# Bringing the last residual to token order: TensorE transposes replaced by 32 by 32 block transposes on VectorE and sixteen on-chip DMAs

## Chip, cores, metric

One core of one Trainium2 chip. The metric is the device time of one execution in microseconds (us).

## What is computed

A two-layer encoder trunk on 512 tokens of width 1024, in float32. Each layer has a mixer and a gated convolutional feed-forward part, both wrapped in RMS norms. What matters here is the end of the second layer:

```python
def rms_norm(x, g):
    y = xf * lax.rsqrt(jnp.mean(xf * xf, axis=-1, keepdims=True) + RMS_EPS) * g
    ...
def conv_ffn(h, w_up, conv_w, conv_b, w_down):
    u = causal_dwconv(h @ w_up, conv_w, conv_b)
    g, val = u[..., :D_FF], u[..., D_FF:]
    return (jax.nn.gelu(g, approximate=True) * val) @ w_down
...
        h = rms_norm(x, norm_ffn_pre[layer])
        f = conv_ffn(h, ffn_w_up[layer], ffn_conv_w[layer], ffn_conv_b[layer], ffn_w_down[layer])
        x = x + rms_norm(f, norm_ffn_post[layer])
```

`D_FF` is 2816. The last line, for layer 1, adds the residual x to the normed output of the down-projection; its result is the output, with tokens as rows.

## The kernel before

Activations are kept with channels on the partitions: `x` is [128, 8, 512], eight tiles of 128 channels by 512 tokens. Every product is made of three matmuls (`three`, L1649 to L1653): each float32 operand is split into a rounded high part and a low remainder, and high x high, high x low and low x high are summed. ScalarE rounds each loaded weight tile (`split_hi`, L707) and VectorE subtracts (`split_lo`, L1103); the low part overwrites the loaded tile.

Weights come in units. SP loads unit u (`load`, L499) into one of three slots, after the unit that last used the slot is done (`slot_free`). TensorE waits at each unit for its low part (`unit_ready`, semaphore `w_lo_done`).

The last down-projection, `last_down`, is written once for each engine and produces tokens on the partitions. It has two halves of 512 output columns. Each half has six units along the 22 k tiles of the hidden width, `WIDE_K` = (0,4), (4,8), (8,12), (12,16), (16,20), (20,22), so five units of four k tiles and one of two. In half 0 a unit runs over four token tiles (`wide_part`), 12 matmuls per k tile. In half 1 the first four units do so too; the last two are run together, token tile by token tile, so that one token tile after the other is done.

The order on each engine is its program's order:

- SP: the load of unit 0, 1, ... 11, each after the unit three before it is done; then the stores of the output.
- TensorE: after each of the first four units of half 0, `turn_x` (L2077) transposes two channel tiles of `x`, four 128x128 blocks each, into two PSUM banks (L2083), against the identity.
- ScalarE: in half 0, for each unit, `split_hi` of the unit two later, then (first four units) two copies of those banks into `x_tok` (L1003). After the six, `token_squares` (L987) of half 0. Then half 1 likewise.
- VectorE: in half 0, `split_lo` of units 2 to 7; then `token_gains(0, t)` for four token tiles, which multiplies the PSUM result by the gain into `m_tok` (L1497); then half 1: `split_lo` of units 8 to 11, and `token_gains(1, t)`, which ends each token tile with the reciprocal of the root and `m_tok * r + x_tok` (L1507).
- TensorE waits for all eight copies (`xtok_copied`) before half 1, as half 1 uses the two banks.

`x_tok` lies in the space of the normed activations' low part (`hx_lo`), which nobody reads in this stage.

Of the kernel before, what the change touches and what calls it, by code (L numbers as in the profile page):

```python
# [13 lines left out]
F32 = mybir.dt.float32  # L14
F32R = mybir.dt.float32r
# [137 lines left out]
def build(nc, io, out):  # L153
# [29 lines left out]
    for s in range(RING):  # L183
        w_lo.append(at(f"w_lo{s}", [P, UK, 2, P], F32R, where[0]))
        w_raw.append(place(f"w_raw{s}", [P, UK, 2, P], F32))
        w_hi.append(place(f"w_hi{s}", [P, UK, 2, P], F32R))
        where[0] += SLOT_PAD
    x = place("x", [P, DT, T], F32)

    m_at = where[0]  # L190
# [80 lines left out]
    gate_w = at("gate_w", [P, 2, LT, P], F32, tables_at)  # L271
    ang, turns, angc = (at(n, [P, T], F32, big0 + (24 + i) * T * 4) for i, n in enumerate(("ang", "turns", "angc")))
    for layer in range(2):
        x_at = big0 + (1 + layer) * DT * T * 4
        w_lo.append(at(f"w_lo_x{layer}", [P, UK, 2, P], F32R, x_at))
        w_raw.append(at(f"w_raw_x{layer}", [P, UK, 2, P], F32, x_at))
        w_hi.append(at(f"w_hi_x{layer}", [P, UK, 2, P], F32R, x_at + DT * T * 4))
    shifted = []
    for s in range(RING):
        a = base + s * (2 * UK * 2 * P * 4 + SLOT_PAD) + SHIFT  # L280
# [33 lines left out]
    probT = [inbig(f"probT{b}", [P, 8, P], F32) for b in range(2)]  # L314

    m_tok = at("m_tok", [P, TT, D], F32, m_at)
    x_tok = at("x_tok", [P, TT, D], F32, m_at + TT * D * 4)
    last_gain = at("last_gain", [P, D], F32, tables_at)

    ps = es.enter_context(nc.psum_tensor("ps", [P, 8 * T], F32))  # L320
# [61 lines left out]
    def sb_set(h):  # L382
# [37 lines left out]
    k_copied, sinkm_done = sem("k_copied"), sem("sinkm_done")  # L420
    s_mm, smax_done, negm_done, p_done, ex_done, sw_step, pn_done, pt_mm, pt_copied, o_mm = (sem(n) for n in (
        "s_mm", "smax_done", "negm_done", "p_done", "ex_done", "sw_step", "pn_done", "pt_mm", "pt_copied", "o_mm"))
    last_gain_in, xtok_mm, xtok_copied, mtok_mm, mtok_sq, mtok_done = (sem(n) for n in (
        "last_gain_in", "xtok_mm", "xtok_copied", "mtok_mm", "mtok_sq", "mtok_done"))
    tok_sum, tok_std, tok_rms, out_done, stored = (sem(n) for n in ("tok_sum", "tok_std", "tok_rms", "out_done", "stored"))


# [62 lines left out]
    def _(sp_):  # L490
# [56 lines left out]
        for layer in range(2):  # L547
            if layer == 1:

                def swap_halves(i):  # L550

                    for b in range(2):
                        sp_.wait_ge(rope_raw, 2 * i + b + 1)
                        for a in range(4):
                            c = a ^ 1
                            sp_.dma_start(rsw[i % 2][b][32 * a:32 * a + 32, :], rp[i % 2][b][32 * c:32 * c + 32, :]).then_inc(rope_sw[i % 2][b], 16)

                for j, c0 in enumerate((D, 0, D + KV * HD, 256)):
                    load_cols(U_QKV + j, w_qkv, c0)
                swap_halves(0)  # L560
                swap_halves(1)
                load_cols(U_QKV + 4, w_qkv, 512)
                load_cols(U_QKV + 5, w_qkv, 768)

                sp_.wait_ge(rope_done, 4)
                for kv in range(KV):
                    a, b = kv % 2, 1 - kv % 2
                    sp_.dma_start(kk[HD * b:HD * b + HD, kv, :], kk[HD * a:HD * a + HD, kv, :]).then_inc(k_copied, 16)

                sp_.wait_ge(v_raw, 4)  # L570
                sp_.dma_start(v1s[0:64, 1:TT, :], v1[64:128, 0:TT - 1, :]).then_inc(v_shift, 16)
                sp_.dma_start(v1s[64:128, 1:TT, :], v1[0:64, 1:TT, :]).then_inc(v_shift, 16)

                for i in (2, 3, 4):
                    swap_halves(i)
                    load_cols(U_OUT[1] + i - 2, io["odd_w_o"], 256 * (i - 2))

                sp_.wait_ge(unit_done, U_QKV + N_QKV)
                load_cols(U_LAST_OUT, io["odd_w_o"], 768)
                sp_.wait_ge(rope_done, 12)  # L580
                sp_.dma_start(last_gain[:], io["norm_ffn_post"][1:2, :].broadcast_to([P, D])).then_inc(last_gain_in, 16)

            if layer == 0:
                for j in range(N_OUT):
                    if U_OUT[0] + j == U_OUT_END:
                        sp_.wait_ge(unit_done, N_IN)
                    load_cols(U_OUT[0] + j, io["even_w_out"], 256 * j)

            w_up = io["ffn_w_up"][layer]

            def load_up(u, j, i=None):
                slot_free(u, i, RING)
                load(u, w_up[bass.ds(j, 1)].rearrange("a p k b n -> p (a k) b n"))

            if layer == 0:
                sp_.wait_ge(av_mm, PAIRS)
            else:
                sp_.wait_ge(o_mm, SW_STEPS)
            for j in range(4):
                load_up(U_UP[layer] + j, j)  # L600
            with sp_.Fori(0, 6) as i:
                for j in range(RING):
                    load_up(U_UP[layer] + 4 + j, i * RING + (4 + j), i)

            if layer == 1:
                w_down = io["ffn_w_down_1"]
                for half in range(2):
                    for c, (k0, k1) in enumerate(WIDE_K):
                        u = U_DOWN[1] + len(WIDE_K) * half + c
                        slot_free(u)  # L610
                        load(u, w_down[half, :, k0:k1], wide(w_raw[buffer(u)])[:, 0:k1 - k0])
                continue
            w_down = io["ffn_w_down_0"]
            def load_down(u, c, i, per=0):
                k0, k1 = DOWN_K[c]
                slot_free(u, i if per else None, per)
                column = bass.ds(i, 1) if per else slice(i, i + 1)
                load(u, w_down[column, :, k0:k1].rearrange("a p k n -> p (a k) n"), whole(buffer(u), k1 - k0))

            with sp_.Fori(0, 3) as i:  # L620
                for c in range(len(DOWN_K)):
                    load_down(U_DOWN[0] + c, c, i, RING)
            for c in range(len(DOWN_K)):
                load_down(U_DOWN[0] + 9 + c, c, 3)
# [76 lines left out]
    def _(act):  # L701
# [287 lines left out]
        def last_down():  # L989

            n = len(WIDE_K)
            for half in range(2):
                for c in range(n):
                    v = U_DOWN[1] + n * half + c + 2
                    if v < N_UNITS:
                        k0, k1 = WIDE_K[(c + 2) % n]
                        split_hi(v, 2 * (k1 - k0))
                    if half == 1 and c == n - 1:
                        act.preload_act_table_set("sqrt_and_others")
                    if half == 0 and c < 4:  # L1000
                        for i in (2 * c, 2 * c + 1):
                            act.wait_ge(xtok_mm, i + 1)
                            act.activation(x_tok[:, :, P * i:P * i + P], bank(turn_bank(i)).rearrange("p (t c) -> p t c", c=P),  # L1003
                                           ACT.Copy).then_inc(xtok_copied, 1)
                for t in range(TT):
                    token_squares(half, t)
                    if half == 1:
                        act.wait_ge(tok_sum, t + 1)
                        act.activation(std[:, t:t + 1], narrow[:, t, 4:5], ACT.Sqrt, scale=1.0 / D, bias=eps).then_inc(tok_std, 1)
# [88 lines left out]
    def _(dve):  # L1098
# [390 lines left out]
        def token_gains(half, t):  # L1489

            if half == t == 0:
                dve.wait_ge(last_gain_in, 16)
            dve.wait_ge(mtok_sq, TT * half + t + 1)
            if half == 1:
                dve.tensor_tensor(narrow[:, t, 4:5], narrow[:, t, 0:1], narrow[:, t, 1:2], ALU.add).then_inc(tok_sum, 1)
# [5 lines left out]
            dve.reciprocal(rcol[:, t:t + 1], std[:, t:t + 1]).then_inc(tok_rms, 1)  # L1501
            dve.wait_ge(tok_rms, t + 1)
            dve.wait_ge(mtok_done, TT + t + 1)
            dve.wait_ge(xtok_copied, DT)
            for h in range(2):
                part = slice(h * D // 2, (h + 1) * D // 2)
                dve.scalar_tensor_tensor(out=m_tok[:, t, part], in0=m_tok[:, t, part], scalar=rcol[:, t:t + 1],  # L1507
# [2 lines left out]
        def last_down():  # L1510

            n = len(WIDE_K)
            for half in range(2):
                for c in range(n):
                    v = U_DOWN[1] + n * half + c + 2
                    if v < N_UNITS:
                        k0, k1 = WIDE_K[(c + 2) % n]
                        split_lo(v, 2 * (k1 - k0))
                for t in range(TT):
                    token_gains(half, t)  # L1520

# [126 lines left out]
    def _(pe):  # L1648
# [425 lines left out]
                             r_hi[:, k - k0], r_lo[:, k - k0], k == 0, k == FT - 1)  # L2074
            return last

        def turn_x(c):  # L2077

            for i in (2 * c, 2 * c + 1):
                if i >= 2:  # L2080
                    pe.wait_ge(xtok_copied, i - 1)
                for t in range(TT):
                    last = pe.transpose(bank(turn_bank(i))[:, P * t:P * t + P], x[:, i, P * t:P * t + P], ident)  # L2083
                last.then_inc(xtok_mm, 1)

        def last_down():

            g_end = group_of(U_DOWN[1])
# [2 lines left out]
            for c in range(n):  # L2091
# [4 lines left out]
                    if c == n - 1 and t < TT - 1:  # L2096
                        last.then_inc(mtok_mm, 1)
                last.then_inc(unit_done, 1)
                if c < 4:
                    if c == 0:  # L2100
                        banks_free(g_end + 1)
                    turn_x(c)
            banks_free(g_end + 2)
            pe.wait_ge(xtok_copied, DT)
            for c in range(WIDE_TAIL):
                unit_ready(U_DOWN[1] + n + c)
                for t in range(TT):
# [200 lines left out]
```

## Time and profile before

| | before |
|---|---|
| median of 3 runs | 1085.07 us (1084.81 to 1085.59) |
| the profiled execution, device time | 1085.26 us |
| its span, first to last instruction | 1083.5 us |
| mean granted TensorE clock | 0.999 |
| TensorE busy | 1074.3 us, 99% |
| VectorE busy | 688.2 us, 64% |
| ScalarE busy | 478.2 us, 44% |
| DMA packets, bytes | 23206, 105.61 MB |

The span is what the trace covers; the device time is 1.8 us longer. TensorE's busy time counts pipelined matmuls, whose records overlap: the distance from one start to the next is what one costs. The down-projection of layer 1 takes about the last 130 us.

### The profile page before, as it was taken

Reading aid. Unit: us, or ns where it says so; the run is one execution under the profiler, and the core shown is the slowest. Engines: PE = TensorE matmul, PEld = TensorE weight load, DVE = VectorE, ACT = ScalarE, POOL = GpSimd, SP = SyncE. Lnnn points to the kernel's source line nnn. Section 1 sums busy time; section 2 is a strip of 40 time slices with the busy share of each in tenths; the row PEclk is TensorE's granted clock in tenths of the full one; section 3 lists DMA queues with packets and bytes.
Section 4 is the critical chain, followed back from the end, with each engine's and each line's share of the span. In section 5 each row is a group of like instructions: output and inputs, shape, how many; then the busy total and the mean of one; then the engine's idle time right before and its main releaser. Section 6 shows DMA issues by size and latency. Waiting matters only on the chain.

```text
span 1083.5 us, 14799 instructions
## 1 busy us (share of the span) xinstructions
PE 1074.3 (99%) x5860; PEld 906.6 (84%) x5860; DVE 688.2 (64%) x925; ACT 478.2 (44%) x691; POOL 59.2 (5%) x55
## 2 busy tenths in 40 slices
PE   9999999999999999999999999999999999999997
PEld 7876889988888888888899877998888888888886
DVE  6784975878767676522257877397867667751323
ACT  6455764645444444312235477464534343432321
POOL 0000002310000000001103000230000000000000
PEclk9999999999999999999999999999999999999999
DMA  7332141122222222232232513312323232321322
GB/s 237 117 117 75 45 153 67 52 79 106 90 103 90 96 97 93 92 107 82 94 118 68 181 59 117 117 40 79 117 78 116 77 116 77 117 78 61 114 97 77
DMA packets 23206, 105.61 MB, mean 97 GB/s; under 512 B 4080, under 2 KB 6896, under 8 KB 12528
## 3 DMA queue, kind: packets, MB, share of 16 engines
q1 hardware_dynamic: 23008, 104.84, 27.9%
q8 instruction: 39, 0.64, 0.2%
q14 instruction: 15, 0.12, 0.0%
q10 hardware_dynamic: 144, 0.01, 0.0%
HBM read 98.15 MB, written 2.10 MB: 93 GB/s over the span
## 4 chain that ended last, share of the span: by engine, by line
PE 93%; DVE 3%; ACT 2%; DMA 1%; issue 1%; SPq 0%; DVEq 0%
PE ps L1651 29%; PE ps L1653 29%; PE ps L1652 29%; PE ps L1835 1%; PE ps L1861 1%; PE ps L1846 1%; DVE ps L1421 1%; PE ps L2132 1%; DVE x L1427 1%; PE ps L2143 1%; DVE hx_lo L1431 1%; PE ps L2159 1%; ACT w_hi_s L707 1%; ACT prob L1056 0%; DVE w_lo_s L1103 0%
## 5 line engine op out<-in xcount | busy, mean ns | idle before, releaser
L1651 PE MATMUL ps<-hx_hi,w_hi 128*128 128x512 f32 x812 | 320.5, 395 | 0.3 <-DVE w_lo L1150 0.3
L1653 PE MATMUL ps<-hx_hi,w_lo 128*128 128x512 f32 x812 | 316.3, 390 | 0.0
L1652 PE MATMUL ps<-hx_lo,w_hi 128*128 128x512 f32 x812 | 316.2, 389 | 0.0
L1103 DVE TENSOR_TENSOR w_lo<-w_raw,w_hi 128x2048 fp32r<-128x2048 f32 (+1 forms) x74 | 167.6, 2265 | 119.5 <-ACT w_hi L707 119.4
L707 ACT ACTIVATE w_hi<-w_raw 128x2048 fp32r<-128x2048 f32 (+1 forms) x76 | 142.2, 1870 | 106.5 <-DMA w_raw<-in_ffn_w_down 90.8
L1651 PEld LDWEIGHTS ps<-hx_hi,w_hi 128*128 128x128 f32 x812 | 152.4, 188 | 37.7 <-issue 6.8
L1653 PEld LDWEIGHTS ps<-hx_hi,w_lo 128*128 128x128 f32 x812 | 152.4, 188 | 31.8
L1652 PEld LDWEIGHTS ps<-hx_lo,w_hi 128*128 128x128 f32 x812 | 152.5, 188 | 31.0 <-issue 0.5
L965 ACT ACTIVATE cg<-ug,vec 128x512 f32<-128x512 f32 x44 | 35.9, 816 | 140.8 <-DVE ug L1467 140.8
L1476 DVE SCALAR_TENSOR_TENSOR cg<-ug,vec,cg 128x511 f32<-128x511 f32 x88 | 65.8, 747 | 20.4 <-ACT cg L965 20.4
L977 ACT ACTIVATE g_hi<-cv 128x512 f32 (+1 forms) x44 | 27.8, 632 | 111.1 <-DVE cv L1485 111.1
L1467 DVE TENSOR_TENSOR ug<-ps,rbc 128x512 f32<-128x512 f32 x44 | 30.3, 690 | 61.4 <-PE ps L1653 61.4
L1651 PE MATMUL ps<-w_hi,g_hi 128*128 128x512 f32 x176 | 68.8, 391 | 0.0
L1653 PE MATMUL ps<-w_hi,g_lo 128*128 128x512 f32 x176 | 68.5, 389 | 0.0
L1652 PE MATMUL ps<-w_lo,g_hi 128*128 128x512 f32 x176 | 68.5, 389 | 0.0
L1476 DVE SCALAR_TENSOR_TENSOR cv<-uv,vec,cv 128x511 f32<-128x511 f32 x88 | 65.8, 747 | 0.0
L1487 DVE TENSOR_TENSOR g_lo<-cv,g_hi 128x512 f32 (+1 forms) x44 | 30.5, 692 | 37.0 <-ACT g_hi L977 37.0
L1651 PE MATMUL ps<-g_hi,w_hi 128*128 128x512 f32 x132 | 51.3, 389 | 0.0
L1652 PE MATMUL ps<-g_lo,w_hi 128*128 128x512 f32 x132 | 51.3, 389 | 0.0
L1653 PE MATMUL ps<-g_hi,w_lo 128*128 128x512 f32 x132 | 51.3, 389 | 0.0
L922 ACT ACTIVATE hx_hi<-x,vec 128x256 fp32r<-128x256 f32 x48 | 24.0, 506 | 34.1 <-DVE x L1427 34.0
L1653 PEld LDWEIGHTS ps<-w_hi,g_lo 128*128 128x128 f32 x176 | 33.0, 188 | 6.9
(260 smaller groups left out, 1878.0 us busy)
## 6 DMA issues: line engine op xcount, KB each, us to landing
w_raw<-in_ffn_w_up SPq DMA_DIRECT2D x40, 1024.0 KB, 4.8
w_raw<-in_ffn_w_down SPq DMA_DIRECT2D x16, 1024.0 KB, 4.9
w_raw<-in_even_w_in SPq DMA_DIRECT2D x6, 1024.0 KB, 4.9
w_raw<-in_even_w_out SPq DMA_DIRECT2D x3, 1024.0 KB, 4.8
w_raw_s<-in_odd_w_qkv SPq DMA_DIRECT2D x3, 1024.0 KB, 4.7
w_raw<-in_odd_w_qkv SPq DMA_DIRECT2D x3, 1024.0 KB, 5.1
w_raw<-in_odd_w_o SPq DMA_DIRECT2D x3, 1024.0 KB, 5.0
rsw<-rp SPq DMA_DIRECT2D x40, 64.0 KB, 2.0
```

Source lines behind the costliest of these rows:

```text
L707: act.activation(w_hi[buffer(u)][:, 0:k], w_raw[buffer(u)][:, 0:k], ACT.Copy).then_inc(w_hi_done, 1)
L922: act.activation(hx_hi[:, i, tokens_of(h)], x[:, i, tokens_of(h)], ACT.Identity, scale=gain(which, layer, i)).then_inc(hx_hi_done, 1)
L965: act.activation(cg[:], ug[:], ACT.Identity, scale=col(ffn_vec(layer, 2, j)), bias=col(ffn_vec(layer, 3, j))).then_inc(center, 1)
L977: act.activation(tile_(g_hi, j), cv[:], ACT.Copy).then_inc(g_hi_done, 1)
L1103: dve.tensor_tensor(w_lo[s][:, 0:k], w_raw[s][:, 0:k], w_hi[s][:, 0:k], ALU.subtract).then_inc(w_lo_done, 1)
L1421: dve.scalar_tensor_tensor(out=bank(6 + h)[:, HALF:T], in0=m[:, i, tokens_of(h)], scalar=gain(*post, i), in1=bank(6 + h)[:, 0:HALF], op0=A ...
L1467: dve.tensor_tensor(halves(ug[:]), out_tile(u, b0, 0), halves(rbc[:]), ALU.mult).then_inc(scaled, 1)
L1476: dve.scalar_tensor_tensor(out=dst[:, s:], in0=src[:, 0:T - s], scalar=col(ffn_vec(layer, 2 - s, j + FT * b)), in1=dst[:, s:], op0=ALU.mul ...
L1487: dve.tensor_tensor(tile_(g_lo, j), cv[:], tile_(g_hi, j), ALU.subtract).then_inc(g_ready, 1)
L1651: pe.matmul(dst, s_hi, r_hi, start=first, stop=False)
L1652: pe.matmul(dst, s_hi, r_lo, start=False, stop=False)
L1653: return pe.matmul(dst, s_lo, r_hi, start=False, stop=last)
```

## The change

The residual is turned in two steps without TensorE and ScalarE.

- VectorE: in half 0, after `split_lo` of the first two units of the loop (units 2 and 3), four transposes each, one for each channel tile of `x`. Each turns every 32 by 32 block of a [128, 512] tile within its group of 32 partitions, into `x_turn` [128, 4096], which lies where `x_tok` was.
- SP: `move_x(a, b)` copies 32 partitions of `x_turn` to 32 partitions of `x_tok`, as 32 runs of 32 floats (128 bytes) on each partition on both sides: 16 DMAs, one for each pair of a source and a destination group, 128 KB each. They go out in pairs after the loads of units 3, 4, ... 10 of the stage. The first waits until all eight transposes are done (`x_turned`).
- `x_tok` now lies over `x` itself.
- VectorE waits for all sixteen DMAs (`x_tok_in` at 256) in the first `token_gains`, half 0 and token tile 0. The wait for the copies in each `token_gains` of half 1 is gone.
- TensorE: `turn_x` and its waits are gone; `banks_free(g_end + 1)`, which stood in the first unit, moves ahead of half 1. ScalarE: its eight copies are gone.

```diff
+    x_at = where[0]
     x = place("x", [P, DT, T], F32)
...
-    x_tok = at("x_tok", [P, TT, D], F32, m_at + TT * D * 4)
+    x_tok = at("x_tok", [P, TT, D], F32, x_at)
+    x_turn = at("x_turn", [P, TT * D], F32, m_at + TT * D * 4)
...
             if layer == 1:
+                def move_x(a, b):
+
+                    if a == b == 0:
+                        sp_.wait_ge(x_turned, DT)
+                    src = x_turn[32 * a:32 * a + 32].rearrange("p (r b j) -> p b r j", b=4, j=32)[:, b]
+                    dst = x_tok[32 * b:32 * b + 32].rearrange("p t (k a j) -> p a (t k) j", a=4, j=32)[:, a]
+                    sp_.dma_start(dst, src).then_inc(x_tok_in, 16)
+
                 w_down = io["ffn_w_down_1"]
                 for half in range(2):
                     for c, (k0, k1) in enumerate(WIDE_K):
                         u = U_DOWN[1] + len(WIDE_K) * half + c
                         slot_free(u)
                         load(u, w_down[half, :, k0:k1], wide(w_raw[buffer(u)])[:, 0:k1 - k0])
+                        n = u - U_DOWN[1] - 3
+                        if 0 <= n < 8:
+                            move_x(n // 2, 2 * (n % 2))
+                            move_x(n // 2, 2 * (n % 2) + 1)
                 continue
...
-                    if half == 0 and c < 4:
-                        for i in (2 * c, 2 * c + 1):
-                            act.wait_ge(xtok_mm, i + 1)
-                            act.activation(x_tok[:, :, P * i:P * i + P], bank(turn_bank(i)).rearrange("p (t c) -> p t c", c=P),
-                                           ACT.Copy).then_inc(xtok_copied, 1)
...
             if half == t == 0:
                 dve.wait_ge(last_gain_in, 16)
+                dve.wait_ge(x_tok_in, 256)
             dve.wait_ge(mtok_sq, TT * half + t + 1)
...
-            dve.wait_ge(xtok_copied, DT)
...
+                    if half == 0 and c < 2:
+                        for k in range(4 * c, 4 * c + 4):
+                            dve.transpose(x_turn[:].rearrange("p (t k c) -> p k t c", t=TT, k=DT)[:, k],
+                                          x[:, k, :].rearrange("p (t c) -> p t c", t=TT)).then_inc(x_turned, 1)
...
-        def turn_x(c):
-
-            for i in (2 * c, 2 * c + 1):
-                if i >= 2:
-                    pe.wait_ge(xtok_copied, i - 1)
-                for t in range(TT):
-                    last = pe.transpose(bank(turn_bank(i))[:, P * t:P * t + P], x[:, i, P * t:P * t + P], ident)
-                last.then_inc(xtok_mm, 1)
...
-                if c < 4:
-                    if c == 0:
-                        banks_free(g_end + 1)
-                    turn_x(c)
+            banks_free(g_end + 1)
             banks_free(g_end + 2)
-            pe.wait_ge(xtok_copied, DT)
```

## Rows read from the trace of the kernel before

**Rows 1.** The page: busy time, share and instructions; the chain's shares by engine.
```profile
PE 1074.3 (99%) x5860; PEld 906.6 (84%) x5860; DVE 688.2 (64%) x925; ACT 478.2 (44%) x691; POOL 59.2 (5%) x55
...
PE 93%; DVE 3%; ACT 2%; DMA 1%; issue 1%; SPq 0%; DVEq 0%
```

**Rows 2.** Chain of waits, 940 to 1084: start us, us, what.
```profile
965.56 0.87 PE ps L2083 x8
...
977.35 0.87 PE ps L2083 x8
...
989.12 0.88 PE ps L2083 x8
...
1000.93 0.87 PE ps L2083 x8
```

**Rows 3.** Timeline of SP's queue: start us, us, engine, line, out<-in; narrow windows.
```profile
965.59 0.33 SPq L499 DMA_DIRECT2D w_raw<-in_ffn_w_down  x1
...
977.38 0.33 SPq L499 DMA_DIRECT2D w_raw<-in_ffn_w_down  x1
...
1029.05 0.33 SPq L499 DMA_DIRECT2D w_raw<-in_ffn_w_down  x1
...
1039.93 0.33 SPq L499 DMA_DIRECT2D w_raw<-in_ffn_w_down  x1
...
1050.81 0.33 SPq L499 DMA_DIRECT2D w_raw<-in_ffn_w_down  x1
```

**Rows 4.** Groups by line, 935 to 1084: busy us, mean ns, idle before.
```profile
L1003 ACT ACTIVATE x_tok<-ps 128x512 f32<-128x512 f32 x8 | 4.3, 595 | 20.3 <-PE ps L2083 20.3
L2083 PE MATMUL ps<-const,x 128*128 128x128 f32 x32 | 4.1, 272 | 0.0
...
L1485 DVE TENSOR_TENSOR cv<-cg,cv 128x512 f32<-128x512 f32 x3 | 2.1, 686 | 0.0
```

**Rows 5.** Timeline of VectorE, 954 to 1084.
```profile
972.43 2.29 DVE L1103 TENSOR_TENSOR w_lo<-w_raw,w_hi 128x2048 fp32r<-128x2048 f32 x1 [5.76 <-ACT w_hi L707]
984.23 2.29 DVE L1103 TENSOR_TENSOR w_lo<-w_raw,w_hi 128x2048 fp32r<-128x2048 f32 x1 [9.50 <-ACT w_hi L707]
...
1021.73 2.48 DVE L1497 TENSOR_TENSOR m_tok<-ps,last_gain 128x512 f32<-128x512 f32 x4
1024.93 2.29 DVE L1103 TENSOR_TENSOR w_lo<-w_raw,w_hi 128x2048 fp32r<-128x2048 f32 x1 [0.72 <-ACT w_hi L707]
```

**Rows 6.** DMA traffic from 20 to 21: packets; queue, kind: packets, MB, share.
```profile
DMA packets 609, 0.16 MB, mean 164 GB/s; under 512 B 606, under 2 KB 606, under 8 KB 608
...
q1 hardware_dynamic: 608, 0.15, 105.5%
```

**Rows 7.** DMA traffic from 1039 to 1046, one load: queue; KB, us to landing.
```profile
q1 hardware_dynamic: 144, 1.05, 40.9%
...
w_raw<-in_ffn_w_down SPq DMA_DIRECT2D x1, 1024.0 KB, 4.9
```

**Rows 8.** DMA traffic from 0 to 4: ScalarE's queue and its one issue.
```profile
q10 hardware_dynamic: 144, 0.01, 2.4%
...
vec<-in_vectors ACTq DMA_DIRECT2D x1, 8.0 KB, 3.0
```

**Rows 9.** Issues by tile, gate_w and rsw: ns min/median/max on the queue.
```profile
L538 SPq DMA_DIRECT2D gate_w<-in_lru_w_a x2: 626/687/748, 13.1 to 13.8; - x2
L538 SPq DMA_DIRECT2D gate_w<-in_lru_w_x x2: 616/1180/1745, 14.5 to 15.2; - x2
...
L556 SPq DMA_DIRECT2D rsw<-rp x40: 507/591/1497, 587.5 to 656.8; - x40
```

**Rows 10.** Windows at the end: PE, PEld, DVE, ACT, POOL busy, granted clock, DMA.
```profile
1080.00:1081.00 1.00, 0.00 (x0) 0.00 (x0) 1.00 (x2) 0.00 (x0) 0.00 (x0) 1.00 0.00 0
1081.00:1082.00 1.00, 0.00 (x0) 0.00 (x0) 0.01 (x1) 0.00 (x0) 0.00 (x0) 0.59 0.81 301
1082.00:1083.50 1.50, 0.00 (x0) 0.00 (x0) 0.00 (x0) 0.00 (x0) 0.00 (x0) 0.50 0.40 149
```

**Rows 11.** Timeline of TensorE at the end.
```profile
1077.13 0.39 PE L1651 MATMUL ps<-w_hi,g_hi 128*128 128x512 f32 x1
1077.36 0.39 PE L1652 MATMUL ps<-w_lo,g_hi 128*128 128x512 f32 x1
1077.59 0.39 PE L1653 MATMUL ps<-w_hi,g_lo 128*128 128x512 f32 x1
```

More of the change, by code:

```diff
@@ L273, in build @@
     for layer in range(2):
[L274 to L277, printed above, removed]
+        own_at = big0 + (1 + layer) * DT * T * 4
+        w_lo.append(at(f"w_lo_x{layer}", [P, UK, 2, P], F32R, own_at))
+        w_raw.append(at(f"w_raw_x{layer}", [P, UK, 2, P], F32, own_at))
+        w_hi.append(at(f"w_hi_x{layer}", [P, UK, 2, P], F32R, own_at + DT * T * 4))
     shifted = []
@@ L422, in build @@
         "s_mm", "smax_done", "negm_done", "p_done", "ex_done", "sw_step", "pn_done", "pt_mm", "pt_copied", "o_mm"))
-    last_gain_in, xtok_mm, xtok_copied, mtok_mm, mtok_sq, mtok_done = (sem(n) for n in (
-        "last_gain_in", "xtok_mm", "xtok_copied", "mtok_mm", "mtok_sq", "mtok_done"))
+    last_gain_in, x_turned, x_tok_in, mtok_mm, mtok_sq, mtok_done = (sem(n) for n in (
+        "last_gain_in", "x_turned", "x_tok_in", "mtok_mm", "mtok_sq", "mtok_done"))
     tok_sum, tok_std, tok_rms, out_done, stored = (sem(n) for n in ("tok_sum", "tok_std", "tok_rms", "out_done", "stored"))
```

## The prediction

> **What bounds the kernel now.** The profile's page comes first: TensorE is busy for 99% of the span and is 93% of the chain that ended last, VectorE 64% and ScalarE 44% [rows 1]. So anything taken from TensorE's instruction stream is time, and anything that makes it wait is time too; work on the other engines is free until a matmul waits for it. Then the chain of waits over the last stage: it runs through matmuls only, and four stretches of eight transposes stand in it [rows 2]. Then the queue of transfers, VectorE's timeline and the matmul cadence around the change, to see what each engine had to spare and in which order it does things.
>
> Number the down-projection's weight units 0 to 11 (six per half of the columns). Unit n is loaded when unit n-3 is done (three slots), rounded by ScalarE (L707), subtracted by VectorE (L1103) and then multiplied. A unit of four k tiles lasts 10.88 us: the loads of units 9, 10 and 11 go out at 1029.05, 1039.93 and 1050.81, each at the end of units 6, 7 and 8 [rows 3].
>
> **What is removed.** 32 transposes of 128x128. In the chain each stretch of eight takes 0.87 or 0.88 us; 0.87 + 0.87 + 0.88 + 0.87 = 3.5 us, all on the path [rows 2]. The page's mean of 272 ns for one is pipelined length and would overstate it. ScalarE's eight copies (595 ns each, 4.8 us) lie in its idle time; it even waits 20.3 us for those transposes [rows 4]. They give back nothing. So -3.5 us.
>
> **What is added beside other work.** VectorE gets eight transposes of 128x512. No such row exists; the nearest is a 128x512 two-input operation at 686 ns [rows 4]. I take 0.7 us each, with 0.55 and 1.4 as bounds. The first four follow the subtraction of unit 2 and the last four that of unit 3, which ends at 972.43 + 2.29 = 974.7; then VectorE was idle for 9.5 us [rows 5]. The turned residual is complete at 974.7 + 2.8 = 977.5 (at most 980.3). SP waits for that ahead of the first pair of block DMAs, and the load of unit 4 is queued behind. That load would go out at 977.38 - 0.87 = 976.5; its weights were ready 984.23 + 2.29 - 977.38 = 9.1 us after issue [rows 3, 5]. TensorE wants unit 4 at the end of unit 3, three units of 10.88 after the end of unit 0 at 965.59, that is 998.2 [rows 3]. So this load can go out as late as 989.1: 11.6 us after 977.5, for a pair of issues that I price below at some 4 us. Hidden. If a pair took over 11.6 us, TensorE would wait here first.
>
> **The sixteen DMAs.** Each moves 32 partitions by 32 runs of 128 bytes: 1024 small packets, 128 KB; a pair is 2048. The nearest stretch is the setup, where packets of 256 bytes are nearly alone: 608 packets in 1 us, at 164 GB/s [rows 6]; a whole load of 1 MB in large packets keeps the engines busy for 40.9% of 7 us = 2.9 us [rows 7]. By that a pair keeps the engines busy for 2048 / 608 = 3.4 us. The other bound is packets of 64 bytes on ScalarE's queue: 144 of them took 2.4% of 16 engines over 4 us = 1.54 us of engine time, 10.7 ns each, so 2048 / 16 x 10.7 ns = 1.4 us [rows 8]. 128 bytes lie between; I take 3 us, as neither row has SBUF as its source. SP's own time: 256 packets took it 0.62 to 1.75 us to issue, 32 packets within SBUF 0.51 to 1.50 us [rows 9]. The usual value for 1024 is unknown; I take about 2 us each, inside the transfer's own time. Per unit of 10.88 us this is 4.9 us of load plus 3 us of pair, so no backlog builds up.
>
> The Trainium skill, in "DMA: Bandwidth & Descriptors", Specifications, says that a transfer reaches line rate only from 512 bytes up, which speaks against 128-byte runs. If a run of 128 bytes costs what 512 bytes cost, a pair costs what 1 MB costs (my estimate), 2.9 us, and the sum is as below. The trace agrees in kind: 164 GB/s at 256 bytes.
>
> **The wait that decides.** In L1489 token_gains VectorE now waits, at half 0 and tile 0, for all sixteen DMAs. The diff issues pairs after the loads of units 3 to 10. The last pair therefore stands behind the load of unit 10, and that load waits for the end of unit 7. Behind VectorE's wait are queued the four multiplications of half 0 and then the subtraction for unit 8. TensorE needs just that after unit 7. Before, these ran at 1021.73 and 1024.93, 15 us ahead of need [rows 5]. Now the order is a chain: unit 7 done, load 10, last pair, four multiplications, subtraction 8, unit 8. Its pieces:
> - Unit 7 ends at 1039.93 - 3.5 = 1036.4 [rows 2, 3].
> - From there to the landing of the last pair: a 1 MB load lands 4.9 us after its issue [rows 7], and the pair's 3 us come behind it on the same engines, with 0.5 us for its own completion: 8.4 us. Bounds: 6.3 us (pair at 1.4 us, fully overlapped completion), 14 us (pair at 9 us).
> - Four multiplications, 2.48 us, then one subtraction, 2.29 us: 4.77 us [rows 5].
> TensorE stands still for 8.4 + 4.8 = 13.2 us (11.1 to 18.8).
>
> **The clock.** At the end of the kernel the last matmul ends at 1078; the granted clock is 1.00 up to 1081, 0.59 in the next us and 0.50 after [rows 10]. A stall of 13 us outlasts that, so TensorE comes back at the lower level, 1.2 GHz, where a matmul takes twice its 0.227 us from start to start [rows 11]. No row shows a restart, so the price lies between nothing and a loss of one weight row's twelve matmuls, 2.7 us, or somewhat over; I take 2.0 us. By the Trainium skill, "TensorE: Matmul & The Clock Gate", Part 1, sustained work brings the higher level back soon; no run here shows it yet.
>
> After the stall the rest is unchanged: from the start of unit 8 to the end, 1083.5 - 1039.9 = 43.6 us. The load of unit 11 follows unit 8 and has as much slack as before.
>
> **Sum.** 1083.5 - 3.5 + 13.2 + 2.0 = 1095.2 us of span. The profiled run took 1085.26 us, 1.8 more than its span, so 1097.0; that run lies 0.2 us above the median of the three, which leaves 1097 after rounding.
>
> **Rivals.**
> A. Slower by far: the small packets cost SP as much as the worst issue seen. 1.745 us for 256 packets is 7 us for 1024, 14 us a pair [rows 9]. It decides from about 10.5 us a pair, where SP no longer keeps up with a unit of 10.88 us. Then eight pairs and the seven loads between run back to back from 977.5: 8 x 14 + 7 x 0.33 = 114 us, to 1092; landing 1, VectorE 4.8, rest 43.6: span 1141, time 1143. For it: those rows are the only ones with small pieces. Against: that one issue stood behind a full queue, and the other three took 0.62 to 0.75 us. The Trainium skill, "VectorE: DVE Perf Modes", The three transpose paths, says that an ordinary strided copy used as a transpose is 19 times slower than the hardware path; here the inner 32 elements are contiguous on both sides, so I do not expect it to hold. Chance 0.10.
> B. Faster: the wait in token_gains ends before VectorE must turn to unit 8, by 1036.4 - 4.8 = 1031.6. Then nothing is late and only the -3.5 us stay: 1081.6. It needs the count of 256 to be met before the last pair is issued, or pairs issued earlier than the loads beside them. Sixteen DMAs of 16 make exactly 256 and SP issues in order, so the text of the diff speaks against it. Chance 0.04.
> C. The wait is real but far shorter: the last pair lands with the load (5 us) and no clock is lost: 1083.5 - 3.5 + 9.8 + 1.8 = 1091.6. For it: the transfer is small in bytes (256 KB a pair). Chance 0.08.
>
> **Chances and range.** The forecast of 1097, with its own span of 1092 (lower bounds: 11.1 of stall, about 0.5 of clock, 1093.4, less 1 us) to 1105 (18.8 of stall and 2.7 of clock give 1103.3), holds 0.78. The range takes part of C and part of what lies between the forecast and A: 1091 to 1107. A measurement of this kernel tells changes over 0.2%, 2.2 us. Faster 0.04, within 0.2% 0.02 (a wait that costs just what the transposes gave), slower 0.94.
>
> **What would show it.** Right: in the waits of the new profile TensorE (L1651) has one long wait of 11 to 19 us on VectorE's L1103, near 1036; VectorE has a wait of some 20 us on the DMA of the residual before its first L1497; L2083 and L1003 are gone; the granted clock dips to 0.5 after about 1039 and recovers after the restart. The load of unit 10 goes out near 1036.4, the block issues right behind it. Wrong: no wait of TensorE there (B); TensorE waits already at units 4 and 6, with SP never idle (A); a pair that lands more than 14 us after its load's issue; or a clock that stays low for long after the restart.

## The result, and the profile after

| | before | after |
|---|---|---|
| median | 1085.01 us (1084.81 to 1085.59, 4 runs) | 1095.28 us (1094.36 to 1096.58, 4 runs) |
| ratio, 95% interval | | 1.0095 [1.0082, 1.0108] |
| span of the profiled run | 1083.5 us | 1093.7 us |
| mean granted TensorE clock | 0.999 | 0.994 |

The change makes the kernel slower by 0.95%, 10.3 us. The forecast was 1097.0 us in a range of 1091 to 1107.

The chain that ended last, as the views of the changed kernel give it for the stretch from 1015 to 1060 (start us, us, what), has most of the story. Before, it went from matmul to matmul here, as the same view's shares by line say:

```profile
by line: PE ps L1652 33.8%; PE ps L1651 33.3%; PE ps L1653 33.1%
```

Now:

```profile
1036.04 0.24 PE ps L1666
1036.30 0.33 SPq L501
1036.67 0.59 SPq L614
1037.31 5.56 DMA x_tok<-x_turn
1042.95 2.48 DVE m_tok L1507 x4
1045.43 2.21 DVE w_lo L1112
1047.69 0.80 PE ps L1664
1048.48 0.43 PE ps L1665
...
1052.32 0.30 PE ps L1665
1052.63 0.23 PE ps L1666
```

Read it downwards: TensorE ends unit 7, SP sends the load of unit 10 (L501), then the last pair of block DMAs (L614); their landing lets VectorE do the four multiplications (L1507) and the subtraction for unit 8 (L1112), and only then TensorE goes on, at first with 0.43 us for a matmul in place of 0.23. From the load's issue at 1036.30 to the landing it is 1042.95 - 1036.30 = 6.65 us; with VectorE's part, 1047.69 - 1036.30 = 11.4 us.

The list of who waited for whom, from 950 to 1094 (us in total, times, longest), shows the two new waits:

```profile
DVE m_tok L1507 <- DMA x_tok<-x_turn: 24.1, 1, 24.1
...
PE ps L1664 <- DVE w_lo L1112: 11.4, 1, 11.4
```

VectorE's 24.1 us take away the lead that it had had over TensorE: before, its multiplications ran at 1021.73 [rows 5]; now they start at 1042.95. VectorE's timeline after, with the transposes in it:

```profile
966.58 2.49 DVE L1530 STREAM_TRANSPOSE x_turn<-x 128x512 f32<-128x512 f32 x4
...
974.50 2.48 DVE L1530 STREAM_TRANSPOSE x_turn<-x 128x512 f32<-128x512 f32 x4
...
1016.52 2.29 DVE L1112 TENSOR_TENSOR w_lo<-w_raw,w_hi 128x2048 fp32r<-128x2048 f32 x1 [8.41 <-ACT w_hi L721]
1042.95 2.48 DVE L1507 TENSOR_TENSOR m_tok<-ps,last_gain 128x512 f32<-128x512 f32 x4 [24.14 <-DMA x_tok<-x_turn]
1045.35 6.68 DVE L1112 TENSOR_TENSOR w_lo<-w_raw,w_hi 128x2048 fp32r<-128x2048 f32 x3
```

After the wait three subtractions stand in one row: those of units 8, 9 and 10. The first two had been held up behind the wait; TensorE wanted unit 8's. SP's queue, which answers to [rows 3]:

```profile
977.01 1.38 SPq L614 DMA_DIRECT2D x_tok<-x_turn  x2
978.44 0.68 SPq L501 DMA_DIRECT2D w_raw<-in_ffn_w_down  x1
...
1025.42 0.33 SPq L501 DMA_DIRECT2D w_raw<-in_ffn_w_down  x1
1025.79 1.30 SPq L614 DMA_DIRECT2D x_tok<-x_turn  x2
1036.30 0.33 SPq L501 DMA_DIRECT2D w_raw<-in_ffn_w_down  x1
1036.67 1.30 SPq L614 DMA_DIRECT2D x_tok<-x_turn  x2
1061.06 0.33 SPq L501 DMA_DIRECT2D w_raw<-in_ffn_w_down  x1
```

The load of unit 10 goes out at 1036.30 in place of 1039.93: 3.6 us earlier, which is what the transposes had cost up to there. The load of unit 11 goes out 10.2 us later than before; the loss is made between these two issues. The windows of the stall (columns: length; PE, PEld, DVE, ACT, POOL busy; granted clock; DMA share, GB/s):

```profile
1036.00:1038.00 2.00, 0.27 (x2) 0.00 (x0) 0.00 (x0) 0.00 (x0) 0.00 (x0) 1.00 0.46 74
1038.00:1040.00 2.00, 0.00 (x0) 0.00 (x0) 0.00 (x0) 0.00 (x0) 0.00 (x0) 0.67 0.84 319
1040.00:1042.00 2.00, 0.00 (x0) 0.00 (x0) 0.00 (x0) 0.23 (x1) 0.00 (x0) 0.50 1.13 253
...
1050.00:1052.00 2.00, 2.00 (x6) 1.61 (x5) 2.00 (x1) 0.00 (x0) 0.00 (x0) 0.50 0.00 0
1052.00:1054.00 2.00, 2.00 (x9) 1.61 (x9) 0.04 (x1) 0.00 (x0) 0.00 (x0) 0.91 0.00 0
1054.00:1056.00 2.00, 2.00 (x11) 1.65 (x10) 0.00 (x0) 0.00 (x0) 0.00 (x0) 1.00 0.00 0
```

TensorE stands still, the granted clock goes from 1.00 to 0.50 (2.4 to 1.2 GHz), and it is back at 1.00 after a few us of matmuls. TensorE's timeline has the first matmul after the stall and the thirteenth:

```profile
1047.69 0.80 PE L1664 MATMUL ps<-w_hi,g_hi 128*128 128x512 f32 x1 [11.42 <-DVE w_lo L1112]
...
1052.70 0.39 PE L1664 MATMUL ps<-w_hi,g_hi 128*128 128x512 f32 x1
```

The sum of the profiled runs closes: the twelve matmuls from 1047.69 to 1052.70 took 5.0 us where 12 x 0.227 = 2.7 us is usual. That is 2.3 us more, nearly all of it the clock's (the run with TensorE kept busy, below, puts the clock at 2.1 us), and -3.5 + 11.4 + 2.3 = +10.2 = 1093.7 - 1083.5.

### The profile page after: what moved, and what is told of

Same layout as the page of the kernel before. It is cut to its first block, busy times and chain, and to the rows that moved or that the text cites. A ratio compares the mean times of both kernels' runs of the same rounds, so it can differ in the third digit from the quotient of the medians.

```text
span 1093.7 us, 14751 instructions
## 1 busy us (share of the span) xinstructions
PE 1071.9 (98%) x5828; PEld 903.4 (83%) x5828; DVE 693.3 (63%) x933; ACT 474.1 (43%) x683; POOL 59.1 (5%) x55
## 4 chain that ended last, share of the span: by engine, by line
PE 91%; DVE 4%; ACT 2%; DMA 1%; issue 1%; SPq 1%; DVEq 0%; ACTq 0%
PE ps L1664 29%; PE ps L1665 28%; PE ps L1666 28%; PE ps L1848 1%; PE ps L1874 1%; DVE ps L1430 1%; PE ps L1859 1%; DVE x L1436 1%; DVE w_lo_s L1112 1%; DVE hx_lo L1440 1%; PE ps L2132 1%; PE ps L2143 1%; DMA x_tok<-x_turn 1%; PE ps L2159 1%; DMA w_raw<-in_even_w_in 0%
## 5 line engine op out<-in xcount | busy, mean ns | idle before, releaser
L1112 DVE TENSOR_TENSOR w_lo<-w_raw,w_hi 128x2048 fp32r<-128x2048 f32 (+1 forms) x74 | 167.5, 2266 | 100.7 <-ACT w_hi L721 100.6
L1664 PE MATMUL ps<-w_hi,g_hi 128*128 128x512 f32 x176 | 69.6, 395 | 11.4 <-DVE w_lo L1112 11.4
L1664 PEld LDWEIGHTS ps<-w_hi,g_hi 128*128 128x128 f32 x176 | 33.6, 191 | 18.9 <-DVE w_lo L1112 11.8
```

The lines of the kernel that those rows point to most:

```text
L1112: dve.tensor_tensor(w_lo[s][:, 0:k], w_raw[s][:, 0:k], w_hi[s][:, 0:k], ALU.subtract).then_inc(w_lo_done, 1)
L1664: pe.matmul(dst, s_hi, r_hi, start=first, stop=False)
```

## The experiments

Theory: the whole loss, the slower clock after the stall included, comes from where VectorE's wait stands in its order and where the last pair stands in SP's; the DMAs and the block transposes cost nothing themselves. Rival: the small packets, SP's issues or memory contention take part of it.

**The wait moved to where it is needed.**

```diff
             if half == t == 0:
                 dve.wait_ge(last_gain_in, 16)
-                dve.wait_ge(x_tok_in, 256)
...
             dve.wait_ge(mtok_done, TT + t + 1)
+            dve.wait_ge(x_tok_in, 256)
```

> The changed kernel with one line moved: the wait for the sixteen DMAs stands in the last step of half 1, where the wait for ScalarE's copies stood, and no longer in half 0. All DMAs stay where they are. Theory (the place of the wait makes VectorE's subtraction for unit 8 late): no stall of TensorE near 1036, no dip of the clock there, and only the transposes' 3.5 us are gone: 1085.0 - 3.5 = 1081.5 us. Rival (the 16384 small packets or SP's issues delay loads or contend with TensorE for memory): the loss stays with the DMAs, so 1088 to 1095 us, with waits of TensorE or longer distances between matmul starts.

Measured: 1081.43 us (1081.13 to 1082.03, 5 runs) against 1085.05, ratio 0.9965 [0.9951, 0.9979]. The DMAs go out as in the changed kernel, the last pair included; VectorE's timeline has its old order again, and there is no wait for a DMA in it:

```profile
1016.77 2.29 DVE L1112 TENSOR_TENSOR w_lo<-w_raw,w_hi 128x2048 fp32r<-128x2048 f32 x1 [8.44 <-ACT w_hi L721]
1018.98 2.48 DVE L1506 TENSOR_TENSOR m_tok<-ps,last_gain 128x512 f32<-128x512 f32 x4
1022.56 2.29 DVE L1112 TENSOR_TENSOR w_lo<-w_raw,w_hi 128x2048 fp32r<-128x2048 f32 x1 [1.10 <-ACT w_hi L721]
```

One line turns +10.3 us into -3.6 us. This version beats both kernels; so do, by less, the three below that leave the wait in half 0 and issue the DMAs earlier (1081.77, 1082.24 and 1082.93 us), and of these the one in fours is too near to tell apart.

**The price of the turning alone.** The kernel before without transposes and copies; its output leaves out the residual.

```diff
-                    if half == 0 and c < 4:
-                        for i in (2 * c, 2 * c + 1):
-                            act.wait_ge(xtok_mm, i + 1)
-                            act.activation(x_tok[:, :, P * i:P * i + P], bank(turn_bank(i)).rearrange("p (t c) -> p t c", c=P),
-                                           ACT.Copy).then_inc(xtok_copied, 1)
...
-            dve.wait_ge(xtok_copied, DT)
...
-                                         in1=x_tok[:, t, part], op0=ALU.mult, op1=ALU.add).then_inc(out_done, 1)
+                                         in1=m_tok[:, t, part], op0=ALU.mult, op1=ALU.add).then_inc(out_done, 1)
...
-                if c < 4:
-                    if c == 0:
-                        banks_free(g_end + 1)
-                    turn_x(c)
+            banks_free(g_end + 1)
             banks_free(g_end + 2)
-            pe.wait_ge(xtok_copied, DT)
```

> The kernel before with the whole turning of the residual left out: no transposes on TensorE, no copies on ScalarE; the last step adds m_tok instead of the residual, so the output lacks it. It gives the price of the transposes on the path alone. Theory (0.87 us for each of four stretches): 1085.0 - 3.5 = 1081.5 us. A rival that counts 32 records of 272 ns would give 8.7 us, 1076.3. If moving the work to VectorE and the DMAs is free but for the wait, this equals the run with the wait moved within 0.3 us.

Measured: 1081.42 us (1080.95 to 1082.39, 6 runs), ratio 0.9967 [0.9955, 0.998]. The 3.5 us of the chain's four stretches are right, not the 8.7 us of 32 records. And it equals the run with the wait moved to 0.01 us of median: with the wait in its place, eight transposes on VectorE, sixteen issues on SP and 2 MB of 128-byte runs show no cost that these runs can resolve (the interval of each ratio is 2.7 to 3 us wide). That speaks against the rival.

**The DMAs in fours, the wait left alone.**

```diff
-                        if 0 <= n < 8:
-                            move_x(n // 2, 2 * (n % 2))
-                            move_x(n // 2, 2 * (n % 2) + 1)
+                        if 0 <= n < 4:
+                            for b in range(4):
+                                move_x(n, b)
```

> The changed kernel with the wait left in half 0, but the sixteen DMAs issued in fours behind the loads of units 3, 4, 5 and 6. Theory (the wait ends late only because the last pair stands behind the load of unit 10): the last four go out near 998.6 and land by about 1006, VectorE turns to the multiplications near 1018.5, nothing is late: 1081.5 us, as with the wait moved. Rival (a wait of VectorE for DMAs at this place costs in itself, or the packets cost): clearly more, 1085 or above. Four DMAs take SP 2.6 us and the engines some 4 us, so the load of unit 4 goes out about 1.3 us later than in the changed kernel, which its slack hides.

Measured: 1081.77 us (1081.64 to 1083.07, 6 runs), ratio 0.997 [0.9958, 0.9983]. The early wait is harmless once the last DMA no longer stands behind the load of unit 10. So it takes both, the wait's place and the queue's order. SP's issues, expected at 2.6 us for four, went less smoothly: the four groups took 2.85, 6.06, 4.41 and 5.39 us. Here is the second group (SP's queue), in which one issue alone took 4.00 us:

```profile
981.06 1.30 SPq L614 DMA_DIRECT2D x_tok<-x_turn  x2
...
982.41 4.00 SPq L614 DMA_DIRECT2D x_tok<-x_turn  x1
```

They delayed no load past its slack: in this run's list of waits TensorE has none in this stage.

**One pair earlier.** A dose between the two.

```diff
-                        if 0 <= n < 8:
-                            move_x(n // 2, 2 * (n % 2))
-                            move_x(n // 2, 2 * (n % 2) + 1)
+                        if 0 <= n < 7:
+                            for q in ((0, 1) if n == 0 else (n + 1,)):
+                                move_x(q // 2, 2 * (q % 2))
+                                move_x(q // 2, 2 * (q % 2) + 1)
```

> The changed kernel with the pairs one load earlier: two pairs behind the load of unit 3, then one behind each load of units 4 to 9. The wait stays in half 0. Theory (the last pair's landing sets when VectorE goes on): the last pair stands behind the load that goes out at 1025.4, lands 6.65 us later at 1032.1; four multiplications and the subtraction end at 1036.8 to 1036.9; TensorE is done with unit 7 at 1036.3, so a stall of 0.5 us and no dip of the clock: 1082.0 us. One step of a unit, 10.88 us, takes 11.4 + 2.1 - 0.5 = 13 us off the changed kernel. Rival (stall not set by that landing): a time much nearer to 1095 than to 1082.

Measured: 1082.93 us (1081.78 to 1083.38, 10 runs), ratio 0.9978 [0.9969, 0.9988]. The waits and the start of unit 8:

```profile
DVE m_tok L1508 <- DMA x_tok<-x_turn: 13.6, 1, 13.6
...
PE ps L1665 <- DVE w_lo L1113: 0.6, 1, 0.6
```

```profile
1036.10 0.39 PE L1667 MATMUL ps<-w_hi,g_lo 128*128 128x512 f32 x1
1037.12 0.50 PE L1665 MATMUL ps<-w_hi,g_hi 128*128 128x512 f32 x1 [0.63 <-DVE w_lo L1113]
1037.46 0.40 PE L1666 MATMUL ps<-w_lo,g_hi 128*128 128x512 f32 x1
```

Unit 8 starts 1037.12 - 1036.10 - 0.23 = 0.8 us late, where 0.5 was expected. VectorE still waited 13.6 us, and almost none of it reached TensorE: a wait costs only what goes beyond the slack behind it. Taking the last pair one unit of 10.88 us forward took 12.4 us off the median.

**TensorE kept busy through the stall.** Twelve float32 matmuls with zeros, added to the banks of half 1, between unit 7 and unit 8. The trace has each of the twelve as two records.

```diff
+                    if half == 0 and c == 2:
+                        dve.memset(zeros[:], 0.0).then_inc(zeros_set, 1)
...
             for c in range(WIDE_TAIL):
+                if c == 2:
+                    pe.wait_ge(zeros_set, 1)
+                    for i in range(12):
+                        pe.matmul(wide_bank(1, i % TT), zeros[:, 0:P], zeros[:], start=False, stop=False)
                 unit_ready(U_DOWN[1] + n + c)
```

> The changed kernel, but TensorE does twelve matmuls of zeros (float32, 128x512, each some 0.85 us, added to the banks of half 1, which they leave as they are) between unit 7 and the wait for unit 8. This fills about 10.3 us of the stall of 11.4 us. Theory (the stall costs its 11.4 us and then 2.1 us more, as TensorE comes back at 1.2 GHz for its first ten matmuls): unit 8 starts when it did, the clock stays at 1.00, the first matmuls are 0.227 us apart, and the time falls by 2.1 us from 1095.3 to 1093.2. Rival (the slow first matmuls come from something else, such as VectorE's subtractions beside them): no gain, 1095.3.

Measured: 1092.95 us (1092.6 to 1093.75, 5 runs), 2.3 us below the changed kernel; ratio to the kernel before 1.0076 [1.0062, 1.009]. TensorE's timeline, a window of its clock, and the loads of units 10 and 11 on SP's queue:

```profile
1035.31 10.46 PE L2112 MATMUL ps<-zeros 128*128 128x512 f32 x24
1046.93 0.50 PE L1667 MATMUL ps<-w_hi,g_hi 128*128 128x512 f32 x1 [1.16 <-DVE w_lo L1113]
1047.26 0.39 PE L1668 MATMUL ps<-w_lo,g_hi 128*128 128x512 f32 x1
1047.49 0.39 PE L1669 MATMUL ps<-w_hi,g_lo 128*128 128x512 f32 x1
...
1049.79 0.39 PE L1667 MATMUL ps<-w_hi,g_hi 128*128 128x512 f32 x1
```

```profile
1044.00:1048.00 4.00, 2.84 (x10) 1.36 (x9) 4.00 (x4) 0.00 (x0) 0.00 (x0) 1.00 0.00 0
```

```profile
1035.50 0.33 SPq L502 DMA_DIRECT2D w_raw<-in_ffn_w_down  x1
...
1058.14 0.33 SPq L502 DMA_DIRECT2D w_raw<-in_ffn_w_down  x1
```

Everything in this profiled run is 0.8 us earlier from the start of the stage on, so compare distances. Unit 8 starts 1046.93 - 1035.50 = 11.4 us after the load of unit 10 goes out, as in the changed kernel. But its matmuls are 0.23 us apart from the second on, with VectorE's subtractions beside them all the same: the first twelve take 1049.79 - 1046.93 = 2.9 us in place of 5.0. From the load of unit 10 to that of unit 11 it is 22.64 us in place of 24.76, again 2.1 us less. So the slow matmuls in the changed kernel come from the clock, at 2.1 us by the traces; the medians' 2.3 us agree within their spread. The other 11.4 us are the stall.

**All sixteen at once.** The other limit: the slack that the prediction gave the load of unit 4.

```diff
-                        if 0 <= n < 8:
-                            move_x(n // 2, 2 * (n % 2))
-                            move_x(n // 2, 2 * (n % 2) + 1)
+                        if n == 0:
+                            for a in range(4):
+                                for b in range(4):
+                                    move_x(a, b)
```

> The changed kernel with all sixteen DMAs behind the load of unit 3, ahead of the load of unit 4; the wait stays in half 0. It tests the slack that the prediction gave this load: it may go out as late as 989.1. Sixteen issues of 0.65 us put it at 977.0 + 10.4 = 987.5, but its data stand behind 2 MB of small packets (some 0.85 us for each 128 KB, 13.6 us, from 977.8 to 991.4): it lands near 995.0 and its low part is ready near 999.3, where TensorE wants it at 998.2. So a stall of about 1.1 us at unit 4 and none at unit 8: 1082.6 us. Rival (loads overtake or share the engines with the small packets): no stall, 1081.5.

Measured: 1082.24 us (1081.75 to 1083.36, 9 runs), ratio 0.9973 [0.9964, 0.9983]. SP's queue, then the DMA traffic from 975 to 998 in 40 slices, then TensorE:

```profile
976.88 11.70 SPq L614 DMA_DIRECT2D x_tok<-x_turn  x16
```

```profile
GB/s 0 0 0 0 0 70 170 194 189 175 170 178 172 187 180 168 195 177 167 172 181 199 171 174 165 218 206 171 370 442 399 356 385 335 50 28 0 0 0 0
```

```profile
997.25 0.39 PE L1667 MATMUL ps<-w_hi,g_lo 128*128 128x512 f32 x1
998.41 0.50 PE L1665 MATMUL ps<-w_hi,g_hi 128*128 128x512 f32 x1 [0.77 <-DVE w_lo L1113]
```

The issues took 11.7 us (0.73 us each, 10.4 us in all was expected), the small packets moved at some 180 GB/s, and the weights came only after them at some 380. Unit 4 started 998.41 - 997.25 - 0.23 = 0.9 us late, near the 1.1 us expected. So loads do queue behind the block DMAs; in pairs there is room for that.

## Why the prediction was right, step by step

- The transposes' 3.5 us: confirmed by the run without the turning (-3.6 us) and by the load of unit 10 in the changed kernel, 3.6 us earlier.
- VectorE's transposes: 0.67 us each where 0.7 was taken from a two-input operation [rows 4]; hidden, the turned residual was complete at 977.0 (977.5 expected).
- The wait that decides: the mechanism and its place came out as written, its length within the bounds, and two single edits (the wait's place, the queue's order) each remove it.
- Its size was the term most off. From the load's issue to the last landing the prediction had 8.4 us; it was 6.65 us. The pair was taken at 3 us, near the row with 256-byte packets [rows 6]. The sixteen in a row took 0.73 us each, 1.5 us a pair, about what the 64-byte row gave as lower bound (1.4 us) [rows 8]. The forecast could bear a pair priced at twice its cost, as the pair is only 3 of the 13.2 us of the stall. The stall was 11.4 us for 13.2, close to the lower bound of 11.1. VectorE's part was right, 4.7 us for 4.8.
- SP's issue was guessed at about 2 us for 1024 packets; it took 0.59 to 0.67 us in the changed kernel. The rows with 256 packets [rows 9] could not be scaled with the count.
- The clock: 2.0 us taken. The first twelve matmuls lost 2.3 us, 2.1 of it gone when the clock was kept up. The 2.0 was a choice between nothing and 2.7 us, as no row showed a restart, so that it came out so near is in part luck.
- Together, the stall's 11.4 - 13.2 = -1.8 us and the restart's 2.3 - 2.0 = +0.3 us give -1.5 us, and 1097.0 - 1.5 = 1095.5, the profiled run's 1095.53.
- Rival A priced SP's issues at 14 us a pair; they took 1.30 us a pair in the changed kernel and 1.46 us with all sixteen in a row, so it was wrong by a factor of about ten, and SP was never the limit. Rival B's time, 1081.6, is what the kernel takes with the wait in its proper place. Rival C had a landing of 5 us; the truth lay between it and the forecast.
- By the line rate that the Trainium skill, "DMA: Bandwidth & Descriptors", Specifications, gives from 512 bytes up, a pair was put at 2.9 us; it took 1.5 us here. The same page of the Trainium skill, section Why small descriptors are slow, says that the penalty is for HBM and that transfers within SBUF are spared. The trace agrees in part: 128-byte runs within SBUF moved at some 180 GB/s, faster than 164 for 256-byte runs in the setup [rows 6], but at half of the some 380 for large runs from HBM.

## What to carry to other kernels

A wait belongs directly ahead of the first instruction that needs it, since all that is queued behind it on its engine inherits it; ask of each wait which load, in which queue, must finish first, and whether that load itself waits for the engine that is being held up. Work taken off the bounding engine gives only its start-to-start time, and an engine that is 63% busy can still stop the one that is 98% busy through one instruction out of place. A stall of TensorE can also cost something after it: here the one of 11.4 us cost a further 2 us.

## What the runs showed of the hardware that was not expected

- SP issues a DMA of 1024 pieces of 128 bytes within SBUF in 0.59 to 0.67 us, about as long as one of 32 pieces of 2 KB (median 0.59 us, [rows 9]). In fours behind a load the issues were uneven: one took 4.00 us. The sixteen in a row took 0.67 to 0.70 us each.
- In the stall of 11.4 us, which began at 1036.3, the granted clock was 0.67 in the stretch from 1038 to 1040 and 0.50 from 1040 on (2.4 to 1.2 GHz), and the twelve matmuls after it took 2.3 us longer than usual. Twelve matmuls of zeros in the stall kept it at 1.00. After a wait of 0.6 to 0.8 us (one pair earlier, all at once) nothing of this showed: the granted clock stayed at 1.00, and the second matmul after it was already 0.23 to 0.24 us from the third.
